# PEER expert picks in groups of two instead of four, ten row slots, other work behind every second group

## What was changed

A group has two picks. The two buffers of `dots`, `gelus`, `pick_w` and `diag` are each half as large, and there are 256 groups in place of 128, each with its own gelu and its own multiplication by the gates. Of a former group in which TensorE had three picks, the even new group gives TensorE both of its picks and the odd one gives it one; with four it has two and two, and with two one and one. The pieces of mixers and routing run behind every second group, at the same picks as before. The ten slots stay.

```diff
--- before.py
+++ after.py
@@ -33,10 +33,10 @@
 QUARTERS = 4
 QH = PH // QUARTERS
 QP = PICKS // QUARTERS
-GROUP = 4
+GROUP = 2
 GROUPS = PICKS // GROUP
 ROWS = 10
-ALL = 2 * GROUPS
+ALL = 2 * PICKS
 RING = 6
 W_SLOTS, W_SIZE = 5, 2048
 LOWEST = -3.0e38
@@ -93,7 +93,8 @@
     return 4 if routes_at(u, g) else 3
 
 
-TE_PICKS = [te_picks_of(u, g) for u in range(UNITS) for g in range(GROUPS)]
+TE_PICKS = [te_picks_of(u, g // 2) // 2 if g % 2 else -(-te_picks_of(u, g // 2) // 2)
+            for u in range(UNITS) for g in range(GROUPS)]
 TE_BEFORE = [sum(TE_PICKS[:i]) for i in range(UNITS * GROUPS + 1)]
 VE_BEFORE = [i * GROUP - n for i, n in enumerate(TE_BEFORE)]
 
@@ -148,8 +149,9 @@
             rest.run(-1)
         for g in range(GROUPS):
             group_of_picks(u, g)
-            rest.run(g)
-            after.run(g)
+            if g % 2:
+                rest.run(g // 2)
+                after.run(g // 2)
         rest.run(ALL)
         after.run(ALL)
```

## What the kernel has to compute

```python
def peer(h, w_q, sub_keys, u_tab, v_tab):
    b, s, dm = h.shape
    t = b * s
    xt = h.reshape(t, dm)
    qry = (xt @ w_q).reshape(t, PEER_HEADS, 2, PEER_HALF)
    scores = jnp.einsum('thpd,pkd->thpk', qry, sub_keys).astype(jnp.float32)
    top_s, top_i = lax.top_k(scores, PEER_TOPK)
    cand = top_s[:, :, 0, :, None] + top_s[:, :, 1, None, :]
    best_s, best_c = lax.top_k(cand.reshape(t, PEER_HEADS, PEER_TOPK * PEER_TOPK), PEER_TOPK)
    i1 = jnp.take_along_axis(top_i[:, :, 0], best_c // PEER_TOPK, axis=-1)
    i2 = jnp.take_along_axis(top_i[:, :, 1], best_c % PEER_TOPK, axis=-1)
    experts = i1 * PEER_N_KEYS + i2
    gates = jax.nn.softmax(best_s, axis=-1).astype(h.dtype)
    nb = t // PEER_TOKEN_BLOCK

    def block(inp):
        xb, eb, gb = inp
        act = jax.nn.gelu(jnp.einsum('td,thkd->thk', xb, u_tab[eb]), approximate=False)
        return jnp.einsum('thk,thkd->td', gb * act, v_tab[eb])

    out = lax.map(block, (xt.reshape(nb, PEER_TOKEN_BLOCK, dm),
                          experts.reshape(nb, PEER_TOKEN_BLOCK, PEER_HEADS, PEER_TOPK),
                          gates.reshape(nb, PEER_TOKEN_BLOCK, PEER_HEADS, PEER_TOPK)))
    return out.reshape(b, s, dm)

def reference(x, norm_mix, norm_ffn, hy_w_in, gm_v_norm, gm_w_s, gm_b_s, ret_norm, hy_w_out,
              mla_w_down, mla_q_norm, mla_w_q_up, mla_kv_norm, mla_w_kv_up, mla_w_out,
              peer_w_q, peer_sub_keys, peer_u, peer_v, final_norm):
    for layer in range(DEPTH):
        j = layer // 2
        h = rmsnorm(x, norm_mix[layer])
        if layer % 2 == 0:
            x = x + gmlp_retention_mixer(h, hy_w_in[j], gm_v_norm[j], gm_w_s[j], gm_b_s[j],
                                         ret_norm[j], hy_w_out[j])
        else:
            x = x + mla(h, mla_w_down[j], mla_q_norm[j], mla_w_q_up[j], mla_kv_norm[j],
                        mla_w_kv_up[j], mla_w_out[j])
        h = rmsnorm(x, norm_ffn[layer])
        x = x + peer(h, peer_w_q[layer], peer_sub_keys[layer], peer_u[layer], peer_v[layer])
    return rmsnorm(x, final_norm)
```

## The kernel as it stood

| what | value |
|---|---|
| median of 3 runs | 1632.06 us (1629.24 to 1632.11) |
| the profiled execution, its own time | 1633.37 us |
| its span | 1631.6 us |
| VectorE (DVE) busy | 1089.6 us, 67% |
| TensorE (PE) busy | 1294.7 us, 79% |
| ScalarE (ACT) busy | 335.4 us, 21% |
| GpSimd (POOL) busy | 631.9 us, 39% |
| DMA | 658.56 MB, mean 404 GB/s |

### Its profile

One profiled execution on the slowest core, in us unless ns is written; L12 is line 12 of the kernel. 1 busy time (PEld: TensorE's weight loads), 2 busy tenths in 40 slices (PEclk: granted clock), 3 DMA queues, 4 the chain that ended last, 5 costly groups with the idle time before them and its releaser, 6 DMA issues. The chain is left out here.

```text
span 1631.6 us, 11102 instructions
## 1 busy us (share of the span) xinstructions
PE 1294.7 (79%) x3212; PEld 596.0 (37%) x3212; DVE 1089.6 (67%) x2496; ACT 335.4 (21%) x843; POOL 631.9 (39%) x529
## 2 busy tenths in 40 slices
PE   7998989676887695878798786888799676767766
PEld 3444434232343242443344242434344232322222
DVE  1117856795657695768647695777658696868665
ACT  0203222211212122131221122232222121122111
POOL 1002323243434544434343444434344445545551
PEclk9999999798898897999899897999899888989888
DMA  9966999999999999999999999999999999999995
GB/s 377 421 267 283 405 421 422 420 388 422 421 420 422 421 412 419 420 422 405 419 422 420 417 411 419 421 419 401 422 417 388 422 422 422 421 421 416 421 421 216
DMA packets 92060, 658.56 MB, mean 404 GB/s; under 512 B 10496, under 2 KB 10512, under 8 KB 13664
## 3 DMA queue, kind: packets, MB, share of 16 engines
q0 software_dynamic: 74432, 538.82, 79.9%
q1 hardware_dynamic: 17568, 119.04, 17.8%
HBM read 656.77 MB, written 1.05 MB: 403 GB/s over the span
## 5 line engine op out<-in xcount | busy, mean ns | idle before, releaser
L774 PE MATMUL moe<-rows,diag 128*128 128x512 f32 x1628 | 841.1, 674 | 312.5 <-ACT diag L1005 312.5
L427 POOL DMA_INDIRECT rows<-in_peer_uv,experts x512 | 624.5, 1220 | 957.5 <-PE moe L774 564.8
L1366 DVE CUSTOM_DVE_ANT_0 rows<-rows,h 128x1024 f32<-128x1024 f32 x512 | 615.9, 1224 | 376.2 <-DMA rows<-in_peer_uv,experts 374.0
L774 PEld LDWEIGHTS moe<-rows,diag 128*128 128x128 f32 x1628 | 341.6, 215 | 787.4 <-issue 406.7
L470 PE MATMUL ring<-w_ring,work 128*128 128x512 f32 x544 | 239.3, 593 | 3.7 <-ACT work L804 2.0
L998 ACT ACTIVATE gelus<-dots 128x4 f32<-128x4 f32 x128 | 26.3, 206 | 973.9 <-DVE dots L1366 973.9
L1005 ACT ACTIVATE diag<-ident,pick_w 128x128 f32<-128x128 f32 x407 | 132.9, 391 | 128.3 <-DVE pick_w L1377 128.3
L470 PEld LDWEIGHTS ring<-w_ring,work 128*128 128x128 f32 x544 | 102.3, 190 | 127.3 <-issue 126.2
L1347 DVE SCALAR_TENSOR_TENSOR x<-rows,pick_w,x 128x1024 f32<-128x1024 f32 x105 | 134.5, 1281 | 0.5
L470 PE MATMUL ring<-rows,work 128*128 128x512 f32 x208 | 92.8, 601 | 4.5 <-DMA rows<-in_hy_w_in 2.6
L470 PEld LDWEIGHTS ring<-rows,work 128*128 128x128 f32 x208 | 39.4, 193 | 52.0 <-issue 49.4
(11 more groups left out here) (129 smaller groups left out, 633.1 us busy)
## 6 DMA issues: line engine op xcount, KB each, us to landing
w_ring<-in_hy_w_in SPq DMA_DIRECT2D x25, 1024.0 KB, 10.3
w_ring<-in_peer_w_q SPq DMA_DIRECT2D x24, 1024.0 KB, 11.8
rows<-in_hy_w_in SPq DMA_DIRECT2D x15, 1024.0 KB, 26.6
w_ring<-in_hy_w_out SPq DMA_DIRECT2D x11, 1024.0 KB, 13.7
rows<-in_peer_w_q SPq DMA_DIRECT2D x8, 1024.0 KB, 6.2
rows<-in_peer_uv,experts POOLq DMA_INDIRECT x512, 12.5
w_ring<-in_mla_w_out SPq DMA_DIRECT2D x8, 1024.0 KB, 12.8
w_ring<-in_mla_w_down SPq DMA_DIRECT2D x8, 704.0 KB, 11.0
```

The source lines that it names most:

```text
L427: pool.indirect_dma_start(rows[:, slot, :], None, a["peer_uv"], bass.IndirectOffsetOnAxis(experts[:, u % 2, p:p + 1], 0)).then_inc(rows_la ...
L774: last = nc.tensor.matmul(moe[:, c * BANK:(c + 1) * BANK], diag[:, group % 2, k, :], rows[:, slot, D + c * BANK:D + (c + 1) * BANK], start ...
L1366: last = nc.vector.tensor_tensor_reduce(out=rows[:, slot, 0:D], in0=rows[:, slot, 0:D], in1=h[:], scale=1.0, scalar=0.0, op0=ALU.mult, op1 ...
```

## Expected

The prediction took DMA bandwidth to bound the kernel where the change acts. It summed 4.5 us (chain at the end), 3 us (earlier last rows) and 1 us (dips) to 8.5 us faster: likeliest 1623.5 us, range 1613 to 1635.

## Measured

About level: a run takes 0.16% less time than it did.

The changed kernel takes 1629.3 us (1626.95 to 1631.56), the kernel before 1631.96 us in the same comparison: a ratio of 0.9984, with a 95% interval of 0.9978 to 0.9990, so 2.6 us or 0.16% faster. The forecast was 8.5 us faster. The profiled execution took 1629.72 us, with a span of 1628.0 us. That is 0.4 us above the median of its kernel, and the profiled execution of the kernel before, at 1633.37 us, was 1.4 us above its own: the two traces lie 1 us further apart than the medians.

What follows compares the result with a forecast made beforehand.

Steps and rivals of the forecast that it cites:

- DMA bandwidth bounds the steady part, and it can hardly get faster: From about 200 us to the last slice: slices at 401 to 422 GB/s, ceiling 422, bytes unchanged, so hardly any gain.
- The last rows land 3 us sooner, because slots come free sooner: At the end: pairs free slots up to two landings (2.5 us each) sooner, so the last rows land 3 us earlier.
- The dips give 1 us of gain: Where routing keeps VectorE full: added work costs about 2 us per dip, earlier slot release returns about that; 1 us gain.
- About 60 us more on VectorE: On VectorE: more gelus, products and waits for the gelu add about 60 us, nearly all in idle time (67% busy).
- The tail, the chain behind the last row, loses 4.5 us: After the last dot product: four matmuls (1.8 us) replace twelve (5.43), no former row's add, exposed gelu 0.3 us; 4.5 us off.
- The rival of a slower kernel, 1641 us, by a VectorE queue exposed in full: In five or six dips: 2 to 3 us each, some 14 us lost, against 5 won at the end; slower: 0.11.

## Looking back

### Why the forecast was right in direction and over three times too large

The main cause of the outcome, shown: **pairs shorten only the chain behind the last row, and the last row doesn't land sooner.** Changing the last four picks alone to pairs gave 1626.5 us, 5.7 us less than before (3.6 to 7.8), with 4.2 us of it in that chain. Pairs everywhere but there gave 1635.2 us, 3.6 us more than before, with 2.6 us of it in that chain. The whole change gave 2.6 us. The traces of before and after differ by 3.6 us: 0.4 us at the last landing and 3.2 us behind it (8.45 us from the start of the last dot product to the last sum, then 5.22). As the profiled executions lie 1 us further apart than the medians, the 3.2 us cover the whole gain.

- **DMA bandwidth bounds the steady part, and it can hardly get faster: right.** The rows land every 2.5 us in the median in both kernels. What bounds is narrower than the mean of 422 GB/s: one of the 16 DMA engines is behind the others. At the end it alone runs on for 3.4 us in the kernel before and 4.3 us in the changed one (share 0.06, 25 GB/s). The Trainium skill, page "Perfetto Trace Analysis", section "What 'DMA-bound' means", lists specific DMA engines among the things that such a kernel can be bound on; the windows of the end agree.
- **The last rows land 3 us sooner, because slots come free sooner: this step failed.** The last load was issued at 1599.4 us in place of 1604.6 us, 5.2 us sooner, but the last row landed 0.4 us sooner, which is within chance; and of the 2.6 us that the medians gained, the 3.2 us behind the last row leave nothing for it. The time went into the queue: the last load took 16.1 us from issue to landing in place of 11.3, and the median load 17.5 us in place of 12.5. The forecast counted an earlier issue as an earlier landing. But the landing waited for one engine that still had the rows ahead to bring.
- **The dips give 1 us of gain, from the earlier release of slots against the longer work of VectorE: this failed too.** The changed kernel has no dips before 800 us and other ones behind it, down to 377 GB/s in a slice. The landings don't follow them: with the mean rate at 147 GB/s the rows went on landing at 2.5 us. Adding up the lost bandwidth of slices is no sum of lost time when the buffers hide it. In place of a gain there was a small loss: from the landing of the 128th pick to that of the 512th it took 1058.7 and 1059.4 us in the two kernels that run that part in fours, and 1061.5, 1061.1 and 1060.4 us in the three that run it in pairs on ten slots. These are single traces, and what takes the 2 us isn't shown.
- **About 60 us more on VectorE, nearly all of it in idle time, and the rest met by the earlier release: right in size, and right in the balance but for the 2 us above.** The waits before the product with the gates rose from 18.7 to 63.1 us and the products from 20.2 to 40.7 us, 65 us together. With an extra gelu, wait and product added to groups of four, 91 us more on VectorE, the kernel took 1640.7 us, 9.1 us more, and the last row landed 6.7 us later. The changed kernel pays a part of this and landed its last row at the same place as before. So the earlier release gives back at most some 7 us. The first part is measured; the second is the difference of two kernels, and not seen alone.
- **The tail, the chain behind the last row, loses 4.5 us: right mechanism, its term too large by 1.3 us here.** The forecast priced the last group's four matmuls at 1.8 us, on a free TensorE at full clock. In the changed kernel they stood behind the eight of the pair before, which had begun at 1613.55 us; the twelve took 7.1 us, with the clock granted at 0.50 (1.2 GHz) from about 1614.7 to 1618.1 us. With the full clock at that place, in the kernel with only the last four picks in pairs, the tail was 4.2 us shorter than before, near the forecast. One window of the changed kernel at that place (us; busy time of PE, PEld, DVE, ACT, POOL; granted clock; DMA share; GB/s):

```profile
1617.00:1618.00 1.00, 1.00 (x3) 0.48 (x2) 0.92 (x2) 0.74 (x2) 0.00 (x0) 0.50 0.00 0
```

- **The rival of a slower kernel, 1641 us, by a VectorE queue exposed in full:** the kernel with the cost alone took 1640.7 us, but that the numbers agree is chance. The rival counted 14 us lost and 5 us won at the end. The kernel with the cost alone carries more of the cost than pairs do and wins nothing at the end. Pairs themselves showed no such loss; the earlier release of slots is the likely reason.

What the earlier release is worth depends on the slots. On eight slots the groups of four took 1739.0 us and the pairs 1634.3 us: 105 us between them, where on ten slots it is 2.6 us. About 6 us of the 105 are the chain behind the last row, and the rest is rows that land later. With ten the queue already held 12.5 us of a slot's round of 25 us (ten landings of 2.5 us), and 5 more did nothing.

Two other suspects are out or small. Four buffers in place of two for the small tiles gave 1628.7 us, within 0.6 us of the changed kernel. The lowest new slice, near 1080 us, came again with them (374 GB/s) and in the kernel with pairs everywhere but at the end (371), so it belongs to pairs; what places it wasn't traced, and the rows around it landed at the same pace as before, within 0.5 us in 183. The shallower ones (405 to 410) can't be put down to pairs, as the kernel with only the last four picks in pairs also has new ones (402, 409).

Open: why one DMA engine is behind the others; why TensorE's clock was at 0.50 during the last matmuls of all three kernels that ran pairs through on ten slots and of the kernel in fours on eight slots (whose chain behind the last row took 10.7 us), and at 1.00 in the kernel before, the one with only the last four picks in pairs, the one with the cost alone, and pairs on eight slots; and 1.5 us of the gain of the last four picks in pairs alone, which its trace doesn't show behind the last row (its interval reaches down to 3.6 us).

### What to carry to other kernels

Before crediting an earlier load issue, look at the time from issue to landing: if it is well above its least (here 12.5 against 5.5 us), the queue is full, and an earlier issue only lengthens it; the place to spend the shorter hold is fewer buffers. Here two slots of 1 MB could be given up for 1.5 us against the kernel before (2.9 us at the upper end of its interval) and some 4 us against the changed one. Read a dip in the mean DMA rate against the landings, for only they tell whether time was lost. And a finer grain pays where the pipeline drains: the last four picks in pairs were worth more (5.7 us) than pairs everywhere (2.6 us), as a finer grain elsewhere had a price (some 2 us with the earlier release, at most 9 us without it) and, with ten slots, nothing to buy.

### What the runs showed of the hardware that was not expected

One DMA engine ended 3.4 us behind the next to last in the kernel before and 4.3 us in the changed one, and over 6 us behind most of them in the changed one: from 1609 us on the mean share was down to 0.16, and the last row landed near 1615.5 us. A gather that all sixteen engines share is as late as that one. A deeper queue let the others run further ahead (the first increment of the last row came at 1608.7 us in place of 1611.3, some 3 us sooner than before) without moving the last. With eight slots nearly all of the lag was gone: the sixteenth increment came 0.3 us behind the fifteenth in fours and 0.8 us in pairs, in the median, against 2.5 and 5.5 us with ten.

On eight slots in fours the DMA engines' mean share was still 0.98 to 1.00 in most 20 us windows near 1500 to 1600 us, while the rate was 390 to 399 GB/s in place of 422. So a busy share near 1 doesn't say that the full rate is moved:

```profile
1540.00:1560.00 20.00, 14.24 (x23) 5.87 (x24) 14.17 (x48) 2.47 (x8) 6.23 (x8) 0.74 0.98 391
1560.00:1580.00 20.00, 15.36 (x32) 6.28 (x31) 18.12 (x46) 2.97 (x10) 9.94 (x8) 0.91 1.00 399
```
